# Weight slabs of a hybrid encoder layer: each takes the SBUF place that comes free first, and the tail's buffers move over dead values

## Chip, cores and metric

The kernel runs on all 8 cores of one Trainium2 chip. Each core computes 64 of the 512 tokens' outputs. The metric is the device time of the slowest core, in microseconds (us). Core numbers are those of the profile.

## What is computed

One layer with x of shape (1, 512, 1024) in float32: an RMSNorm, one wide input projection, three branches (HGRN2 recurrence, Mamba-2 SSD, cross-attention into 256 memory tokens), a gated merge and an output projection, then a SwiGLU feed-forward.

```python
h = rmsnorm(x, norm_mix_pre[l])
proj = h @ w_in[l]
(hq, hf, hi, hog, sz, sxbc, sdt, xq, gate_logits) = jnp.split(proj, split_pts, axis=-1)
y_hg = hgrn2_mixer(hq, hf, hi, hog, lb_all[l], hg_norm_w[l])
y_ssm = mamba2_mixer(sz, sxbc, sdt, conv_w[l], ...)
y_xa = memory_cross_attention(xq, rmsnorm(mem, norm_mem[l]), w_mem_kv[l])
merged = (gates[:, :, 0] * (y_hg @ w_br_hg[l]) + gates[:, :, 1] * (y_ssm @ w_br_ssm[l])
          + gates[:, :, 2] * (y_xa @ w_br_xa[l]))
x = x + rmsnorm(merged @ w_out[l], norm_mix_post[l])
h = rmsnorm(x, norm_ffn_pre[l])
g, u = jnp.split(h @ w_ffn_up[l], 2, axis=-1)
x = x + rmsnorm((jax.nn.silu(g) * u) @ w_ffn_down[l], norm_ffn_post[l])
```

## The kernel before

All weights come from DRAM as one stream of 234 slabs, numbered 0 to 233, each 128 partitions x 1024 float32 (512 KB). A slab is used once. The order of all work is the list `STEPS`, written out by hand; every engine walks through it and does its own part of each step, so TensorE (PE) uses the slabs in the order of the list. `("A", ...)` steps use one slab for all tokens, with three products on split values; `("B", ...)` steps use slabs for the core's own 64 tokens, mostly four of them, straight from the `raw` buffer (line L704). `("X", half, k)` steps are products of the HGRN2 scores with the tokens (L628), which use no slab. `("T", ...)` steps are transposes (L712).

SyncE (SP) issues the slabs' DMAs in the order of the stream, one after the other (`load(n)`, L533). Before each it waits until the SBUF place that the slab goes to is free, so a wait for one place holds up every slab behind it. The places are 14 of a ring (`RAW_RING`), one more at its end, and 26 that are lent later, when other buffers are dead: `FREED` lists after which slab or step which places are free (`("X", 1, 1)` frees the place at `("V", 0)`, for example). `MORE_RAW` gives for each entry of `FREED` the number of the slab that takes its first place, as (slab of the event) + 14 + (places lent so far) + 1. From this number on the new places stand at the head of the list of free ones; all others are taken in rotation. `LENT_UNTIL` and `TAIL_FIRST` say from which slab on a place isn't used any more because a buffer of the tail lies there.

For the last third of the stream this gives, by counting through the code: slabs 136 to 139 belong to `("B", "og", 1)`, 140 to 143 to `vi 0`, 144 to 147 to `vi 1`, 148 to 151 to `brssm 3`, 152 to 159 to `brhg`, 160 to 167 to `out`, 168 to 211 to the 11 units `up 0` to `up 10`, 212 to 233 to `down 0` to `down 4` (3, 5, 3, 6 and 5 slabs). The places that these slabs wait for are:

- 156 to 163: the eight places freed by the last `f` slab (135); 164 to 167: those of slabs 135 to 138; 168: the place of `own_st`, W, free since the last `own_st` unit (slab 139)
- 169 to 171: the three places freed by `("hgC", 3)`, a VectorE result (L1528)
- 172: the place freed by `("X", 0, 7)`; 173: that of slab 139; 174 to 176: those of slabs 140 to 142
- 177, 178, 179: the places freed by `("X", 1, 1)`, `("X", 1, 3)`, `("X", 1, 5)`; 180 and 181: the two freed by `("X", 1, 7)`
- 182, 183: those of slabs 143 and 144; 184, 185: those of slabs 148 and 149; 186, 187: the two freed by the last slab of `vi 1` (147); then the places of slabs 150, 151 and so on

After `("B", "out", 4)` comes the tail: residual, norm (`x2`), the 11 `up` units with SwiGLU, the `down` units, the last norm and the store. In the tail ScalarE (ACT) copies the upper half of a unit's bank to `btmp` (L974; L1210 for the residual part of `up`, the step `("uxe",)`), VectorE (DVE) adds the halves (L1307). PE may start unit u only when unit u-2 has been added (semaphore `b_evac`). `last_load` (L1191) issues on ACT's queue the DMA of the last norm's weights, `fpost_bc`, 256 KB by broadcast; its first reader is DVE at the end of `down 2` (L1319).

Of the kernel before, what the change touches and what calls it, by code (L numbers as in the profile page):

```python
# [20 lines left out]
ALU = mybir.AluOpType  # L21
# [24 lines left out]
FT = FF // P  # L46
# [15 lines left out]
COLS, _n = {}, 0  # L62
for _name, _w in (("lb0", KT), ("lb1", KT), ("hg", KT), ("conv", TAPS * CONVT), ("cb", CONVT),
# [40 lines left out]
    ("B", "vi", 1), ("hgQ", 1), ("hgN", 1), ("B", "brssm", 3), ("B", "brhg", 0), ("T", "hg", 1), ("lastload",), ("merge", "brssm", 3),  # L104
# [40 lines left out]
SLABS = []  # L145
# [18 lines left out]
LAST_SLAB = {key: n + slabs_of(*key) - 1 for key, n in FIRST_SLAB.items()}  # L164
NSLABS = len(SLABS)
# [24 lines left out]
SMALL, BANK_USE, _uses = {}, {}, {b: 0 for b in range(4, 8)}  # L190
# [21 lines left out]
FREED = [(OWN_DONE, None, (("W", 0),)),  # L212
         (None, ("sY", GROUPS - 1), (("G", 0), ("G", 4), ("G", 8), ("G", 12), ("AT", 8), ("FX", 0))),
         (LAST_F, None, tuple(("ACTS", a) for a in (0, 4, 8, 20, 24, 28)) + tuple(("HI", a) for a in (0, 4))),
         (None, ("hgC", XH - 1), (("KI", 8), ("KI", 12), ("Y", 16))),
         (None, ("X", 0, KT - 1), (("AT", 0),)),
         (None, ("X", 1, 1), (("V", 0),)),
         (None, ("X", 1, 3), (("V", 4),)),
         (None, ("X", 1, 5), (("V", 8),)),
         (None, ("X", 1, 7), (("V", 12), ("AT", 4))),  # L220
         (LAST_SLAB["vi", 1], None, (("KI", 0), ("KI", 4)))]


def freed_after(entry):
    return slabs_before(entry[1]) - 1 if entry[0] is None else entry[0]


FREED.sort(key=freed_after)
MORE_RAW, MORE_AT = [], []
for _slab, _step, _places in FREED:  # L230
    _first = freed_after((_slab, _step)) + RAW_RING + len(MORE_AT) + 1
    MORE_RAW.append((_first, len(_places), _slab, _step))
    MORE_AT += _places
RAW_SLOTS = RAW_RING + len(MORE_AT) + 1

TAIL_FIRST = {("G", 8): slabs_before(("B", "up", 0)), ("G", 0): slabs_before(("B", "up", 1)),
              ("G", 4): slabs_before(("B", "up", 1))}
LENT_UNTIL = {RAW_RING + _i: TAIL_FIRST[_place] for _i, _place in enumerate(MORE_AT) if _place in TAIL_FIRST}
SLOT, SLOT_BEFORE, SLOT_USE = [], [], []
_free, _last, _uses, _new = list(range(RAW_RING)) + [RAW_SLOTS - 1], {}, {}, RAW_RING  # L240
for _n in range(NSLABS):
    for _first, _count, _slab, _step in MORE_RAW:
        if _n == _first:
            _free = list(range(_new, _new + _count)) + _free
            _new += _count
    _free = [_s for _s in _free if _n < LENT_UNTIL.get(_s, NSLABS)]
    _s = _free.pop(0)
    _free.append(_s)
    SLOT.append(_s)
    SLOT_BEFORE.append(_last.get(_s))  # L250
    SLOT_USE.append(_uses.get(_s, 0))
    _last[_s], _uses[_s] = _n, _uses.get(_s, 0) + 1


SPLIT = [n for n in range(NSLABS) if SLABS[n][0] in ("f", "S")]
# [12 lines left out]
def layer(nc, x_in, x_own, pre_in, stream, wdt_in, cols_in, rows_in, valid_in, mem_in, memT_in, post_in, fpost_in, out):  # L268
    with ExitStack() as ctx:
# [19 lines left out]
        ACTS = HI + 4 * HI_RING  # L289
# [4 lines left out]
        r = Region(0, RAW)  # L294
# [30 lines left out]
        row_rs = r("row_rs", [OWN, 3])  # L325
# [51 lines left out]
        og = r("og", [OWN, D])  # L377
        zg = r("zg", [P, INNER])
        z, gate01 = zg[0:OWN, :], zg[OWN:P, :]
        y_tok, fpost_bc, post_bc = zg[0:OWN, 0:D], zg[0:OWN, 0:D], zg[0:OWN, D:2 * D]  # L380
        x_tok = q_tok
        seg = r("seg", [P, T])
        C_AT = (r.at - base) / KB
# [60 lines left out]
        r = Region(ACTS + 12, ACTS + 20)
        x2 = r("x2", [OWN, D])
        mg_st = r("mg_st", [P, KT, OWN])
        h2_st = r("h2_st", [P, KT, OWN])
        r = Region(G_AT, G_AT + 8)
        act_st = r("act_st", [P, FT, OWN])
        a_sig = [r(f"a_sig{i}", [OWN, 256]) for i in range(2)]  # L450
        r = Region(G_AT + 8, G_AT + 12)
        a_up = [r(f"a_up{i}", [OWN, 512]) for i in range(2)]
        up_x = a_up[1]
        row_junk = Region(OWN_AT, OWN_AT + 2)("row_junk", [OWN, 512])
        r = Region(OWN_AT, AT_AT - 2)
        a_tok = [r(f"a_tok{i}", [OWN, 256]) for i in range(2)]
        wo = r("wo", [OWN, D])
        r = Region(Y_AT, Y_AT + 8)
        dn = r("dn", [OWN, D])
        o_row = r("o_row", [OWN, D])  # L460

        bank = [ctx.enter_context(nc.psum_tensor(f"bank{b}", [P, 512], F32)) for b in range(8)]
        sems = {}
# [51 lines left out]
        @block.sync  # L515
        def _(sp):
            def load(n):
                if SLOT_BEFORE[n] is not None:

                    sp.wait_ge(sem("slab_used"), SLOT_BEFORE[n] + 1)  # L520
                for first, count, slab, step in MORE_RAW:
                    if n == first and slab is None:
                        if step[0] == "X":
                            sp.wait_ge(sem("ax"), KT * step[1] + step[2] + 1)
                        elif step[0] == "sY":
                            sp.wait_ge(sem("ysm"), GROUPS)
                        elif step[0] == "hgC":
                            sp.wait_ge(sem("hg_ki"), step[1] + 1)
                        else:
                            sp.wait_ge(sem("small"), SMALL[step] + 1)  # L530
                    elif n == first:
# [366 lines left out]
        def _(act):  # L898
# [365 lines left out]
        def _(dve):  # L1264
# [120 lines left out]
            def up_unit(u, c):  # L1385
                wait(dve, "a_ready", c - 1)
                if c == 1:
                    dve.wait_ge(sem("up_0"), 1)
                add_halves(u, a_up[c % 2][:]).then_inc(sem("b_evac"), 1)
                if c == 0:  # L1390

                    dve.wait_ge(sem("b_evac"), u + 1)
                    dve.wait_ge(sem("row_rs"), 1)
                    STT(a_up[0][:], a_up[0][:], row_rs[:, 0:1], up_x[:], ALU.mult, ALU.add).then_inc(sem("up_0"), 1)
                if c:
                    up_gate(c - 1)

            def up_residual():
                u = UNIT["ux", 0]
                add_halves(u, up_x[:]).then_inc(sem("b_evac"), 1)  # L1400

            def up_gate(c):
                dve.wait_ge(sem("up_sig"), c + 1)
# [445 lines left out]
```

## Time and profile before

| what | us |
|---|---|
| median of 2 runs | 504.57 (503.53 and 505.62) |
| the profiled execution's own time | 503.59 |
| its span, slowest core (core 2) | 501.5 |
| spans of the eight cores | 498.7 to 501.5 |

The time of the profiled execution is 2.1 us over the span of its slowest core. The profile counts microseconds from the first instruction of a core; the time is what the device takes from start to end.

### The profile page before, as it was taken

What the parts mean: (1) busy time and instruction counts of PE and PEld (TensorE: products, weight loads), DVE (VectorE), ACT (ScalarE), POOL (GpSimd) and SP (SyncE); (2) the same over time, 40 slices, a digit from 0 to 9 for tenths busy, and PEclk for the clock granted to TensorE, in tenths of its full rate; (3) what the DMA queues carried; (4) which work ended last, traced back from release to release, by engine and by line L of the source; (5) the groups of instructions that cost most, each with busy time, mean ns of one, the idle gap of its engine ahead of it and who ended that gap; (6) DMA issues with size and microseconds to landing.
All of it is one profiled execution on the core that took longest, in us unless ns stands there. A gap on an engine that the chain in (4) does not pass through costs nothing.

```text
span 501.5 us, 7000 instructions; the slowest of 8 cores (498.7 to 501.5 us)
## 1 busy us (share of the span) xinstructions
PE 486.4 (97%) x2560; PEld 306.2 (61%) x2560; DVE 265.6 (53%) x500; ACT 217.0 (43%) x374; POOL 80.5 (16%) x53
## 2 busy tenths in 40 slices
PE   6999999999999999999999999999999999999993
PEld 4685656666766586687765655666778853433341
DVE  2875588457655533964448637477651035533321
ACT  3733566224333625772232336854844323423311
POOL 2031132311311111131111212303000000000000
PEclk9999999999999999999999999999999999999997
DMA  8999778876668766535889998999899799999991
GB/s 220 351 333 327 219 239 245 251 224 191 189 194 273 232 187 208 146 110 163 250 255 296 320 305 246 308 337 347 258 301 336 260 269 319 339 344 325 320 338 55
DMA packets 39730, 130.78 MB, mean 261 GB/s; under 512 B 4305, under 2 KB 8657, under 8 KB 39442
## 3 DMA queue, kind: packets, MB, share of 16 engines
q1 hardware_dynamic: 35008, 125.36, 79.1%
q10 hardware_dynamic: 4690, 4.99, 3.5%
q8 instruction: 21, 0.34, 0.3%
q14 instruction: 11, 0.09, 0.1%
HBM read 130.07 MB, written 0.26 MB: 260 GB/s over the span
## 4 chain that ended last, share of the span: by engine, by line
PE 91%; DMA 4%; DVE 1%; ACT 1%; issue 1%; POOL 1%; DVEq 0%; POOLq 0%; ACTq 0%
PE bank L615 36%; PE bank L704 34%; DMA raw<-in_stream 4%; PE bank L628 4%; PE bank L712 2%; PE bank L817 2%; PE bank L838 2%; PE bank L828 1%; PE bank L872 1%; PE bank L855 1%; PE bank L831 1%; PE bank L769 1%; PE bank L840 1%; PE bank L757 1%; PE bank L763 1%; PE bank L778 1%
## 5 line engine op out<-in xcount | busy, mean ns | idle before, releaser
L583 POOL TENSOR_TENSOR w_lo<-raw,w_hi 128x1024 fp32r<-128x1024 f32 x31 | 77.6, 2503 | 263.8 <-ACT w_hi L908 263.8
L615 PE MATMUL bank<-h_hi,w_hi 128*128 128x512 f32 (+1 forms) x264 | 105.1, 398 | 0.0
L615 PE MATMUL bank<-h_lo,w_hi 128*128 128x512 f32 (+1 forms) x264 | 101.5, 384 | 0.0
L615 PE MATMUL bank<-h_hi,w_lo 128*128 128x512 f32 (+1 forms) x264 | 101.4, 384 | 0.0
L974 ACT ACTIVATE btmp<-bank 64x512 f32<-64x512 f32 (+1 forms) x52 | 29.9, 583 | 122.8 <-PE bank L704 122.2
L704 PE MATMUL bank<-raw,own_st 128*64 128x512 f32 (+1 forms) x288 | 73.0, 598 | 0.0
L615 PEld LDWEIGHTS bank<-h_hi,w_hi 128*128 128x128 f32 x264 | 49.6, 188 | 24.9 <-issue 14.7
L1294 DVE SCALAR_TENSOR_TENSOR cv<-xpad,cols,cv 128x512 f32<-128x512 f32 x72 | 56.1, 780 | 2.5
L615 PEld LDWEIGHTS bank<-h_hi,w_lo 128*128 128x128 f32 x264 | 49.6, 188 | 10.2
L615 PEld LDWEIGHTS bank<-h_lo,w_hi 128*128 128x128 f32 x264 | 49.7, 188 | 9.4 <-issue 0.5
L1292 DVE TENSOR_SCALAR cv<-xpad,cols 128x512 f32<-128x512 f32 x24 | 15.1, 629 | 74.4 <-ACT xpad L941 69.1
L915 ACT ACT_TABLE_LOAD x32 | 41.1, 1283 | 18.5 <-DVE dte L1538 4.2
L704 PEld LDWEIGHTS bank<-raw,own_st 128*64 128x64 f32 (+1 forms) x288 | 21.9, 139 | 37.3 <-issue 36.2
L941 ACT ACTIVATE xpad<-bank 128x512 f32<-128x512 f32 x24 | 14.3, 595 | 58.1 <-PE bank L615 58.0
L704 PE MATMUL bank<-raw,h_st 128*64 128x512 f32 x160 | 35.4, 595 | 0.0
L908 ACT ACTIVATE w_hi<-raw 128x1024 fp32r<-128x1024 f32 x32 | 33.7, 1052 | 0.2
L628 PE MATMUL bank<-AT,xt 128*128 128x256 f32 x128 | 28.9, 383 | 0.6 <-ACT sxt L966 0.6
L628 PEld LDWEIGHTS bank<-AT,xt 128*128 128x128 f32 x128 | 23.9, 190 | 5.4 <-ACT sxt L966 1.4
L704 PE MATMUL bank<-raw,act_st 128*64 128x256 f32 (+1 forms) x132 | 21.9, 481 | 2.4 <-DMA raw<-in_stream 2.4
L704 PEld LDWEIGHTS bank<-raw,h_st 128*64 128x64 f32 x160 | 11.7, 137 | 20.3 <-issue 20.1
L1307 DVE TENSOR_TENSOR a_up<-bank,btmp 64x512 f32<-64x512 f32 x12 | 8.2, 683 | 23.0 <-ACT btmp L974 22.8
L704 PEld LDWEIGHTS bank<-raw,act_st 128*64 128x64 f32 x132 | 9.4, 143 | 13.2 <-issue 6.3
(268 smaller groups left out, 567.1 us busy)
## 6 DMA issues: line engine op xcount, KB each, us to landing
raw<-in_stream SPq DMA_DIRECT2D x234, 512.0 KB, 10.0
h_tok<-in_x SPq DMA_DIRECT2D x4, 512.0 KB, 8.7
xt<-in_x ACTq DMA_DIRECT2D x4, 512.0 KB, 8.8
memT<-in_memT ACTq DMA_DIRECT2D x1, 1024.0 KB, 10.2
mem<-in_mem ACTq DMA_DIRECT2D x1, 1024.0 KB, 9.8
q_tok<-in_x_own ACTq DMA_DIRECT2D x1, 256.0 KB, 9.2
zg<-in_post ACTq DMA_DIRECT2D x1, 256.0 KB, 10.1
zg<-in_fpost ACTq DMA_DIRECT2D x1, 256.0 KB, 9.5
```

What stands on the lines that cost most here:

```text
L583: g.tensor_tensor(w_lo[SLOT[n]][:], raw[SLOT[n]][:], w_hi[ORDER[n] % HI_RING][:].bitcast(F32), ALU.subtract).then_inc(sem("lo_pool"), 1)
L615: last = mm(bank[use % 2][:, c], l[:, w], rr[:, k, c], start=k == 0 and j == 0, stop=k == KT - 1 and j == 2)
L628: last = mm(bank[use % 2][:, 0:4 * OWN], xt[:, k, t, :], AT[:, half, t].rearrange("p h t -> p (h t)"), start=t == 0, stop=t == TT - 1)
L704: last = mm(bank[2 + unit % 2][at, o0:o0 + width], st, raw[SLOT[n]][:, c0:c0 + width], start=first, stop=final)
L712: last = nc.tensor.transpose(bank[b][:, i * m:(i + 1) * m], tok[:, c0 + i * P:c0 + (i + 1) * P], ident[rowsl, rowsl])
L817: last = mm(bank[a][:, t * P + q * OWN:t * P + q * OWN + OWN], KI[:, b, q, t * P:(t + 1) * P], QT, start=True, stop=True)
L908: f(w_hi[ORDER[n] % HI_RING][:], raw[SLOT[n]][:], ACT.Copy).then_inc(sem("hi_ready"), 1)
L915: act.preload_act_table_set(name)
L941: ins = f(xpad[s % 2][:, 0:T], b[:], ACT.Copy)
L974: f(btmp[u % 2][dst, 0:w], bank[2 + u % 2][src, 0:w], ACT.Copy).then_inc(sem("b_tmp"), 1)
L1292: ch.step(TS(dst, x[:, 0:T], col("conv", 3 * CONVT + ct), col("cb", ct), ALU.mult, ALU.add))
L1294: last = STT(dst, x[:, d:d + T], col("conv", (3 - d) * CONVT + ct), dst, ALU.mult, ALU.add)
```

## The change

Four things change.

1. A slab takes the place that comes free first in the order of `STEPS` (`_free` holds for each place the step, and the slab in it, after which it is free; the smallest is taken). A wait for an event of `FREED` is made by the slab that first takes that place (`FIRST_WAIT`).
2. One more place is lent: `("ACTS", 16)`, after the last slab of `vi 0`. Of the places that the tail needed back, `("G", 8)` is kept to the end, `("G", 0)` is given back at `("B", "up", 4)` (slab 184) and `("G", 4)` at `("B", "down", 1)` (slab 215), before: slabs 168, 172 and 172.
3. The tail's buffers `x2`, `mg_st`, `h2_st`, `a_sig`, `a_up`, `up_x`, `dn`, `o_row` lie elsewhere: `x2` is computed in place over `x_tok`, `a_up` and `dn` lie in `zg`.
4. `fpost_bc` shares its place with `post_bc`, so `("lastload",)` moves from behind `("T", "hg", 1)` to behind `("x2",)` and waits for `x2`.

By counting through the changed code, slabs 125 to 130 take the six places of `("sY", 7)` and slab 124 that of slab 109 (before: 124 to 129, and 130 took that of 109). From slab 156 on the places waited for are now: 156 to 167 as before, 168 W; 169: that of slab 139; 170 to 172: the three of `("hgC", 3)`; 173: that of `("X", 0, 7)`; 174 to 176: those of slabs 140 to 142; 177 and 178: the new one and that of slab 143; 179, 180, 181: those of `("X", 1, 1)`, `("X", 1, 3)`, `("X", 1, 5)`; 182 and 183: those of `("X", 1, 7)`; 184, 185: those of slabs 144 and 145; 186 to 188: that of slab 147 and the two that it frees; 189 on: those of slabs 148, 149 and so on.

```diff
-    ("B", "vi", 1), ("hgQ", 1), ("hgN", 1), ("B", "brssm", 3), ("B", "brhg", 0), ("T", "hg", 1), ("lastload",), ("merge", "brssm", 3),
+    ("B", "vi", 1), ("hgQ", 1), ("hgN", 1), ("B", "brssm", 3), ("B", "brhg", 0), ("T", "hg", 1), ("merge", "brssm", 3),
...
-    ("ux", 0), ("T", "os", 0), ("T", "os", 1), ("x2",), ("ux", 1), ("upo",), ("T", "h2", 0), ("uxe",),
+    ("ux", 0), ("T", "os", 0), ("T", "os", 1), ("x2",), ("lastload",), ("ux", 1), ("upo",), ("T", "h2", 0), ("uxe",),
...
+         (LAST_SLAB["vi", 0], None, (("ACTS", 16),)),
          (LAST_SLAB["vi", 1], None, (("KI", 0), ("KI", 4)))]
...
+def use_key(n):
+
+    kind, c, j = SLABS[n]
+    return STEPS.index(("A" if kind in ("f", "S") else "B", kind, c)), j
+
+
+MORE_AT, FREE_KEY, FREE_BY = [], {}, {}
 for _slab, _step, _places in FREED:
...
+    for _place in _places:
+        _at = RAW_RING + len(MORE_AT)
+        FREE_KEY[_at], FREE_BY[_at] = use_key(_slab) if _step is None else (STEPS.index(_step), 9), (_slab, _step)
+        MORE_AT.append(_place)
...
+TAIL_FIRST = {("G", 0): slabs_before(("B", "up", 4)), ("G", 4): slabs_before(("B", "down", 1))}
...
 for _n in range(NSLABS):
-    for _first, _count, _slab, _step in MORE_RAW:
-        if _n == _first:
-            _free = list(range(_new, _new + _count)) + _free
-            _new += _count
-    _free = [_s for _s in _free if _n < LENT_UNTIL.get(_s, NSLABS)]
-    _s = _free.pop(0)
-    _free.append(_s)
+    _s = min((_at for _at in _free if _n < LENT_UNTIL.get(_at, NSLABS)), key=lambda at: _free[at])
+    assert _free[_s] < use_key(_n)
+    if _s not in _last and _s in FREE_BY:
+        FIRST_WAIT[_n] = FREE_BY[_s]
...
-        y_tok, fpost_bc, post_bc = zg[0:OWN, 0:D], zg[0:OWN, 0:D], zg[0:OWN, D:2 * D]
+        y_tok, fpost_bc, post_bc = zg[0:OWN, 0:D], zg[0:OWN, D:2 * D], zg[0:OWN, D:2 * D]
...
+        x2 = x_tok
+        mg_st = Region(ACTS + 12, ACTS + 14)("mg_st", [P, KT, OWN])
+        r = Region(ACTS + 14, ACTS + 16)
         a_sig = [r(f"a_sig{i}", [OWN, 256]) for i in range(2)]
+        h2_st = Region(C_AT + 2.125, C_AT + 4.125)("h2_st", [P, KT, OWN])
+        act_st = Region(G_AT, G_AT + 8)("act_st", [P, FT, OWN])
+        a_up = [zg[0:OWN, 512 * i:512 * i + 512] for i in range(2)]
+        dn, up_x = zg[0:OWN, 0:D], a_up[1]
...
+                if n in FIRST_WAIT:
+                    slab, step = FIRST_WAIT[n]
+                    if step is None:
                         sp.wait_ge(sem("slab_used"), slab + 1)
+                    elif step[0] == "X":
+                        sp.wait_ge(sem("ax"), KT * step[1] + step[2] + 1)
+                    elif step[0] == "sY":
+                        sp.wait_ge(sem("ysm"), GROUPS)
+                    else:
+                        sp.wait_ge(sem("hg_ki"), step[1] + 1)
...
             def last_load():
-                wait_small(act, ("T", "hg", 1))
+                act.wait_ge(sem("x2"), 2)
                 act.dma_start(fpost_bc, fpost_in.to_broadcast([OWN, D])).then_inc(sem("fpost_in"), 16)
```

## Rows read from the trace of the kernel before

**Rows 1.** The page: busy time, share of the span, instructions of TensorE
```profile
PE 486.4 (97%) x2560; PEld 306.2 (61%) x2560; DVE 265.6 (53%) x500; ACT 217.0 (43%) x374; POOL 80.5 (16%) x53
```
**Rows 2.** Spans of two of the cores
```profile
core 2: 501.5 us, clock 0.994
...
core 7: 500.8 us, clock 0.998
```
**Rows 3.** The chain that ended last: start, length, what
```profile
471.33 20.01 DMA raw<-in_stream
```
**Rows 4.** TensorE's last matmuls: start, length, work [idle before them]
```profile
491.38 3.40 PE L704 MATMUL bank<-raw,act_st 128*64 128x256 f32 x16 [1.53 <-DMA raw<-in_stream]
```
**Rows 5.** Weight loads in down 2, four records to a slab
```profile
478.19 0.14 PEld L704 LDWEIGHTS bank<-raw,act_st 128*64 128x64 f32 x2 [0.29 <-issue]
478.62 0.14 PEld L704 LDWEIGHTS bank<-raw,act_st 128*64 128x64 f32 x2 [0.28 <-issue]
```
**Rows 6.** ScalarE, core 2: ends of down 2, down 3 and down 4
```profile
480.61 0.59 ACT L974 ACTIVATE btmp<-bank 64x512 f32<-64x512 f32 x1 [7.17 <-PE bank L704]
485.79 0.38 ACT L974 ACTIVATE btmp<-bank 64x256 f32<-64x256 f32 x1 [4.59 <-PE bank L704]
...
494.88 0.38 ACT L974 ACTIVATE btmp<-bank 64x256 f32<-64x256 f32 x1 [7.48 <-PE bank L704]
```
**Rows 7.** ScalarE, core 7: ends of down 2 and down 4
```profile
481.35 0.59 ACT L974 ACTIVATE btmp<-bank 64x512 f32<-64x512 f32 x1 [7.16 <-PE bank L704]
...
494.21 0.38 ACT L974 ACTIVATE btmp<-bank 64x256 f32<-64x256 f32 x1 [5.37 <-PE bank L704]
```
**Rows 8.** Windows, core 2: each engine's busy time, granted clock, DMA share, GB/s
```profile
386.00:395.00 9.00, 8.81 (x45) 7.31 (x41) 1.81 (x5) 4.17 (x15) 0.00 (x0) 1.00 0.96 320
395.00:405.00 10.00, 9.78 (x97) 8.72 (x97) 0.42 (x1) 1.89 (x4) 0.00 (x0) 1.00 0.66 215
405.00:424.00 19.00, 18.53 (x100) 7.17 (x98) 9.99 (x23) 5.84 (x19) 0.00 (x0) 1.00 1.00 298
424.00:480.00 56.00, 56.00 (x280) 19.88 (x278) 22.09 (x46) 18.68 (x38) 0.00 (x0) 1.00 1.00 331
...
490.00:495.00 5.00, 3.40 (x16) 1.53 (x16) 0.00 (x0) 0.12 (x1) 0.00 (x0) 0.67 0.11 43
```
**Rows 9.** SP's waits from 384 to 402: us in total, times, longest
```profile
SPq L533 <- PE bank L628: 14.0, 4, 4.2
```
**Rows 10.** SP's one wait from 377 to 383
```profile
SPq L533 <- PE bank L628: 9.4, 1, 9.4
```
**Rows 11.** SP's issues of slabs: up to 382.1, up to 400.9, and the last 33
```profile
L533 SPq DMA_DIRECT2D raw<-in_stream x173: 327/328/3727, 1.7 to 382.0; - x173
...
L533 SPq DMA_DIRECT2D raw<-in_stream x181: 327/328/3727, 1.7 to 400.8; - x181
...
L533 SPq DMA_DIRECT2D raw<-in_stream x33: 470/1248/4182, 422.6 to 472.0; - x33
```
**Rows 12.** TensorE: the four slabs of vi 0, 16 records each
```profile
382.56 3.71 PE L704 MATMUL bank<-raw,sxt 128*64 128x128 f32 x64 [0.61 <-issue]
```
**Rows 13.** All engines from 431.5 to 433.7, around the step uxe
```profile
431.61 0.20 ACT L1228 ACTIVATE row_rs<-row_rs 64x1 f32<-64x1 f32 x1
...
431.72 0.58 ACT L1210 ACTIVATE btmp<-bank 64x512 f32<-64x512 f32 x1
...
432.56 0.68 DVE L1307 TENSOR_TENSOR a_up<-bank,btmp 64x512 f32<-64x512 f32 x1
...
433.39 0.65 PE L704 MATMUL bank<-raw,h_st 128*64 128x512 f32 x2
```
**Rows 14.** DMA issues on ScalarE's queue, ns min/median/max: last_load, and core 3's token loads
```profile
L1191 ACTq DMA_DIRECT2D zg<-in_fpost x1: 482/482/482, 410.6 to 410.6; - x1
...
L957 ACTq DMA_DIRECT2D xt<-in_x x4: 420/506/1726, 251.3 to 263.5; - x4
```
**Rows 15.** From issue to landing, us: the last 33 slabs
```profile
DMA to landing us min/median/max: 17.8/18.8/20.7
```

More of the change, by code:

```diff
@@ L220 @@
          (None, ("X", 1, 7), (("V", 12), ("AT", 4))),
+         (LAST_SLAB["vi", 0], None, (("ACTS", 16),)),
          (LAST_SLAB["vi", 1], None, (("KI", 0), ("KI", 4)))]
[L224 to L229, printed above, removed]
+def use_key(n):
+    kind, c, j = SLABS[n]
+    return STEPS.index(("A" if kind in ("f", "S") else "B", kind, c)), j
+MORE_AT, FREE_KEY, FREE_BY = [], {}, {}
 for _slab, _step, _places in FREED:
-    _first = freed_after((_slab, _step)) + RAW_RING + len(MORE_AT) + 1
-    MORE_RAW.append((_first, len(_places), _slab, _step))
-    MORE_AT += _places
+    for _place in _places:
+        _at = RAW_RING + len(MORE_AT)
+        FREE_KEY[_at], FREE_BY[_at] = use_key(_slab) if _step is None else (STEPS.index(_step), 9), (_slab, _step)
+        MORE_AT.append(_place)
@@ L234 @@
 RAW_SLOTS = RAW_RING + len(MORE_AT) + 1
-TAIL_FIRST = {("G", 8): slabs_before(("B", "up", 0)), ("G", 0): slabs_before(("B", "up", 1)),
-              ("G", 4): slabs_before(("B", "up", 1))}
+TAIL_FIRST = {("G", 0): slabs_before(("B", "up", 4)), ("G", 4): slabs_before(("B", "down", 1))}
 LENT_UNTIL = {RAW_RING + _i: TAIL_FIRST[_place] for _i, _place in enumerate(MORE_AT) if _place in TAIL_FIRST}
-SLOT, SLOT_BEFORE, SLOT_USE = [], [], []
-_free, _last, _uses, _new = list(range(RAW_RING)) + [RAW_SLOTS - 1], {}, {}, RAW_RING
+SLOT, SLOT_BEFORE, SLOT_USE, FIRST_WAIT = [], [], [], {}
@@ L241 @@
+_free = dict(FREE_KEY)
+_free.update({_at: (-1, _at) for _at in list(range(RAW_RING)) + [RAW_SLOTS - 1]})
+_last = {}
 for _n in range(NSLABS):
-    for _first, _count, _slab, _step in MORE_RAW:
-        if _n == _first:
-            _free = list(range(_new, _new + _count)) + _free
-            _new += _count
-    _free = [_s for _s in _free if _n < LENT_UNTIL.get(_s, NSLABS)]
-    _s = _free.pop(0)
-    _free.append(_s)
+    _s = min((_at for _at in _free if _n < LENT_UNTIL.get(_at, NSLABS)), key=lambda at: _free[at])
+    assert _free[_s] < use_key(_n)
+    if _s not in _last and _s in FREE_BY:
+        FIRST_WAIT[_n] = FREE_BY[_s]
@@ L249 @@
     SLOT.append(_s)
     SLOT_BEFORE.append(_last.get(_s))
-    SLOT_USE.append(_uses.get(_s, 0))
-    _last[_s], _uses[_s] = _n, _uses.get(_s, 0) + 1
+    SLOT_USE.append(SLOT.count(_s) - 1)
+    _last[_s], _free[_s] = _n, use_key(_n)
 SPLIT = [n for n in range(NSLABS) if SLABS[n][0] in ("f", "S")]
@@ L442, in layer @@
         assert len(raw) == RAW_SLOTS
[L444 to L449, printed above, removed]
+        x2 = x_tok
+        mg_st = Region(ACTS + 12, ACTS + 14)("mg_st", [P, KT, OWN])
+        r = Region(ACTS + 14, ACTS + 16)
         a_sig = [r(f"a_sig{i}", [OWN, 256]) for i in range(2)]
-        r = Region(G_AT + 8, G_AT + 12)
-        a_up = [r(f"a_up{i}", [OWN, 512]) for i in range(2)]
-        up_x = a_up[1]
+        h2_st = Region(C_AT + 2.125, C_AT + 4.125)("h2_st", [P, KT, OWN])
+        act_st = Region(G_AT, G_AT + 8)("act_st", [P, FT, OWN])
+        a_up = [zg[0:OWN, 512 * i:512 * i + 512] for i in range(2)]
+        dn, up_x = zg[0:OWN, 0:D], a_up[1]
         row_junk = Region(OWN_AT, OWN_AT + 2)("row_junk", [OWN, 512])
@@ L457, in layer @@
         wo = r("wo", [OWN, D])
-        r = Region(Y_AT, Y_AT + 8)
-        dn = r("dn", [OWN, D])
-        o_row = r("o_row", [OWN, D])
+        o_row = Region(Y_AT + 4, Y_AT + 8)("o_row", [OWN, D])
         bank = [ctx.enter_context(nc.psum_tensor(f"bank{b}", [P, 512], F32)) for b in range(8)]
@@ L520, in load @@
                     sp.wait_ge(sem("slab_used"), SLOT_BEFORE[n] + 1)
[L521 to L531, printed above, removed]
-                        sp.wait_ge(sem("slab_used"), slab + 1)
+                if n in FIRST_WAIT:
+                    slab, step = FIRST_WAIT[n]
+                    if step is None:
+                        sp.wait_ge(sem("slab_used"), slab + 1)
+                    elif step[0] == "X":
[4 more added lines that the diff above has]
+                        sp.wait_ge(sem("hg_ki"), step[1] + 1)
                 sp.dma_start(raw[SLOT[n]][:], stream[n]).then_inc(sem(f"raw_in{SLOT[n]}"), 16)
@@ L1388, in up_unit @@
                     dve.wait_ge(sem("up_0"), 1)
-                add_halves(u, a_up[c % 2][:]).then_inc(sem("b_evac"), 1)
+                add_halves(u, a_up[c % 2]).then_inc(sem("b_evac"), 1)
                 if c == 0:
@@ L1393, in up_unit @@
                     dve.wait_ge(sem("row_rs"), 1)
-                    STT(a_up[0][:], a_up[0][:], row_rs[:, 0:1], up_x[:], ALU.mult, ALU.add).then_inc(sem("up_0"), 1)
+                    STT(a_up[0], a_up[0], row_rs[:, 0:1], up_x, ALU.mult, ALU.add).then_inc(sem("up_0"), 1)
                 if c:
@@ L1399, in up_residual @@
                 u = UNIT["ux", 0]
-                add_halves(u, up_x[:]).then_inc(sem("b_evac"), 1)
+                add_halves(u, up_x).then_inc(sem("b_evac"), 1)
             def up_gate(c):
```

## Prediction

> **What bounds the kernel now.** I read the page first, then the chain that ended last, then the end of the trace engine by engine, and last the transfers in windows of time. TensorE is busy for 97% of the span [rows 1], so at most a few us can be won without less work on it. The chain shows where: it is a chain of matmuls until 471.3, then 20.0 us of one slab's DMA, then the last matmuls [rows 3]. The reader is to see that the weights arrive too late only at the very end. There TensorE idles 1.53 us before its last 16 matmuls, and those take 3.40 us at a granted clock whose mean is 0.67 in that window, so part of them ran at the lower of its two levels, 1.2 instead of 2.4 GHz, after the idling [rows 4, 8]. Unhindered, four weight loads, one slab, go by in 0.86 us (0.43 for two [rows 5]).
>
> What the stall costs comes from ScalarE's copies, each of which starts when TensorE has ended a unit. On core 2 `down 3` ends at 485.79 and `down 4`, five slabs, at 494.88 [rows 6]. Five slabs at full pace are 4.30, so it could end at 490.09: the stall costs 4.79. From `down 2` to `down 4` full pace would be 494.88 - 480.61 - 4.79 = 9.48.
>
> Why do the slabs come late? From 424 to 480 the DMA share is 1.00 at 331 GB/s [rows 8], 1.58 us for a slab of 524 KB, against 0.86 that TensorE takes. The stream is drained faster than it is filled, and what saves it is the stock built up before. A slab then lands 18 to 21 us after its issue, all of it queueing [rows 15]: the end is set by when the DMA engines began to be full. They were not full from 395 to 405: share 0.66, 215 GB/s [rows 8]. SP was waiting for "PE L628", the X steps: four waits, 14.0 us [rows 9], and one of 9.4 just before [rows 10]. With only one place granted at each X step, the queue ran dry.
>
> **Part 1, the order of places.** Missing bytes in the 10 us are (331 - 215) x 10 = 1160 KB, 3.5 us of transfer at 331. From 405 to 424, (331 - 298) x 19 = 627 KB are missing too, 1.9 us, and 0.3 from 386 to 395 [rows 8]. What can the new order fill? Up to 382.0 SP had issued 173 slabs, up to 400.8 181 [rows 11], so the wait for `("X", 1, 7)` was made by slab 180. In the changed order slab 182 makes it. Slabs 169 (the place of 139, free before `X` began), 177 and 178 (the new place and that of slab 143, both free when `vi 0` is done, at 386.3 [rows 12]) no longer stand behind X steps. So two more slabs, 1.05 MB or 3.2 us of transfer, are queued when 400.8 comes. After that the new order takes the places of slabs 144 to 147 at once, where the old one took only 144's and then waited for slab 148. So I expect the hole of 3.5 us filled but for a few tenths, and of the 1.9 behind it an unknown part: the stream's end comes 3.2 to 5.7 earlier.
>
> How much is needed? Slab 232 landed at 471.33 + 20.01 = 491.3 [rows 3]; at full pace TensorE wants it at 490.09 - 2 x 0.86 = 488.4, so 2.9 earlier, and 0.3 more for the slab behind it. 3.2 to 5.7 covers it. Once TensorE doesn't wait, more DMA gains nothing. On core 2 the gain is 4.79. On core 7 `down 2` ends at 481.35 and full pace would give 481.35 + 9.48 = 490.83 instead of 494.21 [rows 7]: 3.38. Its span of 500.8 becomes 497.4, core 2's 501.5 becomes 496.7 [rows 2]; core 7 is now the slowest. What is late next is TensorE itself.
>
> Waits move, none is added: SP's queue holds only slab loads and the final store, so behind each wait stand slabs alone. The early shift (slab 124 goes before the `sY` wait, the other five behind it) ends at slab 156, which waits for slab 135 in both. I book nothing: TensorE isn't on a DMA wait there, since the chain has a DMA only at the end; the bound is nothing on both sides.
>
> The trace has 331 GB/s with the queue full [rows 8]. The Trainium skill (HBM Reference, Specifications) states about 358 GB/s for each core when both cores of an HBM domain stream; as an estimate from that, a slab takes 1.46 us, and the stream would end some 5 us sooner still over 45 slabs, which changes nothing once TensorE is the bound. The same rule speaks against the change too: a share that the neighbour uses can't be had by issuing sooner.
>
> **Part 2, returned places.** `("G", 8)`, `("G", 0)` and `("G", 4)` stay longer in the tail, one more is new. In the tail the queue is full (SP's issues take 1.25 us in the median there, up to 4.18 [rows 11], which I read as a full queue), so more places buy nothing. Zero; if the queue weren't full they would help, never harm.
>
> **Part 3, buffers.** The same instructions on other addresses of the same partitions: x2 in place, `a_up` and `dn` in `zg`. Zero on all engines; the reads of the old values come before on the same engine.
>
> **Part 4, `last_load`.** Its issue took 0.48 at 410.6 [rows 14]. Leaving there I book at nothing (at most 0.48 gained). It now stands on ScalarE between the rsqrt of `x2` (ends 431.81) and the copy of `uxe`, and behind it queue that copy, DVE's addition and TensorE's `up 1`. Copy ends 432.30, addition 432.56 to 433.24, first matmul of `up 1` 433.39 [rows 13]: hardly any slack. With 0.48 more the copy ends at 432.78, the addition at about 433.5, the matmul starts at 433.6 or 433.7: 0.26 lost on TensorE, which counts in full now. The bounds: 0.2 with the shortest issue of 0.42, 1.5 with the longest of ScalarE's, 1.73 [rows 14]; a gain is excluded, since work is only added ahead of the copy. I take 0.26 as the same transfer took 0.48. It lands far ahead of its reader at 481, even at 20 us.
>
> **Sum.** 497.4 + 0.26 = 497.7 for core 7; plus 503.59 - 501.5 = 2.1 around the span gives 499.8 for the profiled execution, 3.8 less. That execution lies 1.0 below the median of the runs, 504.57; less 3.8 this is 500.8. I forecast the middle, 500.3.
>
> **Rivals.** (a) Part of the DMA time is regained: after the dry stretch the rate was only 298 [rows 8], perhaps from all cores starting at once, and this may just come earlier. With one slab, 1.6 us, regained the time is 504.57 - 1.6 = 503.0, with two 501.4; say 502.3. For it: the missing bytes behind the hole. Against: 1.05 MB are there to move in any case. (b) No change, 504.4: the bandwidth is the chip's and the bytes come no sooner. Against it, 215 GB/s at a share of 0.66 is a dry queue. Beside it stands that the order isn't what I counted; the code leaves little room. (c) ScalarE's DMA issue costs its longest, 1.5 on TensorE: 501.6. (d) Slower: the issue at 431.8 meets the full DMA queue and blocks ScalarE as SP is held up, up to 4.18 [rows 11]. It decides from an issue of 4.1 + 0.2 = 4.3 on; at 6 us the time is about 506. Against it: ScalarE's queue is another one. The Trainium skill (DMA: Bandwidth & Descriptors, Queues, rings and completion order) says that SP and ScalarE own a ring each on the same 16 engines, served in turn; by that the issue needn't wait behind SP's slabs. The longest in the trace, 1.73, agrees in part.
>
> **Chances.** Forecast 0.68, (a) 0.14, (b) 0.08, (c) 0.06, (d) 0.04. The range leaves out (b) and (d): 503.6 above; below, the stall gone, nothing lost on ScalarE and the lower of the runs as base give 503.53 - 4.1 - 0.5 = 498.9. A measurement tells 2%, 10 us, from no change; only 4.8 us of stall exist, so faster by more has 0.01, slower by more, a far end of (d), 0.02.
>
> **What would show it.** Right: SP's waits on L628 shorter from 384 to 402; DMA share over 0.9 from 395 to 405; no DMA in the chain's end; `down 4` 4.3 us after `down 3`; `up 1` some 0.3 later after `x2`. Wrong: idle time of TensorE in `down 4` still there, or a gap at 433.

## The result, and the profile after

Compared with the kernel before on the same chips, the changed kernel takes 0.9955 of the time, with a 95% interval of 0.994 to 0.997. That is 2.3 us less (1.5 to 3.0) than 504.19, the median of all its executions, so about 501.9. The profiled execution took 501.83 us. In many executions some pairs of cores ran at a mean granted clock of 0.94 or lower and took 22 us more or longer still, whichever kernel ran; all span and stall numbers here take only the other cores, those above 0.985, which I call undisturbed, and the times given for runs only executions in which all eight were. Those have a mean of 504.0 for the kernel before (11) and 501.8 for the changed one (8).

The spans of the profiled execution, first the page's line on TensorE, then two of its cores:

```profile
PE 484.5 (97%) x2560; PEld 305.7 (61%) x2560; DVE 265.8 (53%) x500; ACT 217.5 (44%) x374; POOL 80.4 (16%) x53
```
```profile
core 2: 497.4 us, clock 0.999
...
core 7: 499.8 us, clock 0.992
```

The other six lie between 495.7 and 497.4. Core 2 fell by 4.1 [rows 2], core 7 by only 1.0. The mean of the eight fell from 500.11 to 497.20.

**The transfers.** The windows of core 2 (busy time of PE, PEld, DVE, ACT, POOL, granted clock, DMA share, GB/s), against [rows 8]:

```profile
386.00:395.00 9.00, 8.81 (x49) 7.36 (x46) 1.82 (x5) 4.17 (x15) 0.00 (x0) 1.00 0.98 333
395.00:405.00 10.00, 9.78 (x93) 8.67 (x93) 0.42 (x1) 1.90 (x4) 0.00 (x0) 1.00 0.85 312
405.00:424.00 19.00, 18.53 (x105) 7.45 (x102) 9.93 (x22) 5.56 (x19) 0.00 (x0) 1.00 1.00 312
424.00:480.00 56.00, 55.88 (x278) 19.78 (x274) 22.15 (x46) 19.07 (x39) 0.00 (x0) 1.00 1.00 330
...
490.00:495.00 5.00, 0.66 (x8) 0.14 (x2) 2.24 (x4) 1.39 (x5) 0.00 (x0) 1.00 0.02 6
```

The reader is to see where bytes were gained: (312 - 215) x 10 = 970 KB in the dry stretch, (312 - 298) x 19 = 266 KB behind it and (333 - 320) x 9 = 117 KB ahead of it, together 1.35 MB or 4.1 us at 331 GB/s. Behind 424 the rate is what it was: the bytes were moved earlier, not faster. Core 2 is on the high side. The landing of each slab in the traces gives all eight cores: slab 232 landed on the mean 10.2 us behind the end of `down 2` before, and lands 6.6 behind it after, 3.7 earlier (4.4 on core 2). From 395 to 405 the mean rate of the eight rose from 209 to 305 GB/s, from 405 to 424 only from 308 to 316. In the last window TensorE is nearly done and at full clock, where before it stalled and ran at 0.67.

SP's issues of slabs up to 401.2 (ns least, median, most; from first to last), then its waits from 384 to 402 and its one wait from 377 to 383, against [rows 9 to 11]:

```profile
L528 SPq DMA_DIRECT2D raw<-in_stream x183: 327/328/4278, 1.7 to 401.1; - x183
```
```profile
SPq L528 <- PE bank L623: 11.6, 4, 3.6
```
```profile
SPq L528 <- PE bank L623: 9.1, 1, 9.1
```

The wait for the last X step is again followed by one slab, at 401.1, but that slab is number 182 and not 180: two more are in the queue by then. The waits are only 2.4 us shorter, since they end when TensorE has done the step; what changed is how much was handed over ahead of them.

**The end.** ScalarE's copies on core 2 and core 7, which start when `down 2`, `down 3` and `down 4` end, against [rows 6, 7]:

```profile
481.27 0.59 ACT L969 ACTIVATE btmp<-bank 64x512 f32<-64x512 f32 x1 [7.17 <-PE bank L699]
486.45 0.38 ACT L969 ACTIVATE btmp<-bank 64x256 f32<-64x256 f32 x1 [4.59 <-PE bank L699]
...
490.77 0.38 ACT L969 ACTIVATE btmp<-bank 64x256 f32<-64x256 f32 x1 [2.70 <-PE bank L699]
```
```profile
483.66 0.59 ACT L969 ACTIVATE btmp<-bank 64x512 f32<-64x512 f32 x1 [7.17 <-PE bank L699]
...
493.17 0.38 ACT L969 ACTIVATE btmp<-bank 64x256 f32<-64x256 f32 x1 [2.70 <-PE bank L699]
```

From `down 3` to `down 4` core 2 takes 4.32 where it took 9.09. I call stall the time from the last slab of `down 2` to the last of `down 4` less the full pace of 9.44 (eleven slabs of 0.858). By core it was 3.46, 3.31, 4.83, 3.17, 2.42, 4.17, 2.89 and 3.42 (mean 3.46), and is 0.06, 0.33, 0.06, 0.06, 0.52, 0.22, 0.06 and 0.06 (mean 0.17). Core 2's 4.83, the largest, has a reason of its own: from 490 to 495 its granted clock was 0.67 [rows 8], which is 1.6 us lost, while on the other seven cores the clock stayed at 1.00 to the end of `down 4`. Without it core 2 would have 3.2. The chain that ended last has no DMA at the end any more. Its longest DMA piece stands at the start, on core 7 (start, length, what):

```profile
4.89 15.16 DMA raw<-in_stream
```

**`uxe` and `up 1`.** All engines of core 2 around the moved `last_load`, against [rows 13, 14]:

```profile
432.00 0.20 ACT L1223 ACTIVATE row_rs<-row_rs 64x1 f32<-64x1 f32 x1
432.00 0.48 ACTq L1186 DMA_DIRECT2D zg<-in_fpost  x1
...
432.59 0.59 ACT L1205 ACTIVATE btmp<-bank 64x512 f32<-64x512 f32 x1 [0.39 <-issue]
...
433.22 0.68 DVE L1302 TENSOR_TENSOR zg<-bank,btmp 64x512 f32<-64x512 f32 x1 [0.43 <-ACT btmp L1205]
...
434.05 1.04 PE L699 MATMUL bank<-raw,h_st 128*64 128x512 f32 x3
```

From the start of the last rsqrt step to the first matmul of `up 1` it was 433.39 - 431.61 = 1.78 and is 2.05. From the last slab of `up 0` to the last of `up 3` it is 10.64 on all eight cores, where it was 10.35. ScalarE's issue took 0.48 to 0.51 on all eight, while SP's longest issue from 424 on was 3.5 to 4.3 by core.

**What is late now on core 7.** TensorE at the start (start, length, work, idle before), core 7, and the granted clock of the window 20 to 25 on core 7 and on core 0:

```profile
16.87 1.09 PE L764 MATMUL bank<-ident,h_tok 128*128 128x128 f32 x8
20.10 3.01 PE L699 MATMUL bank<-raw,own_st 128*96 128x512 f32 x4 [2.13 <-DMA raw<-in_stream]
22.91 1.71 PE L764 MATMUL bank<-ident,h_tok 128*128 128x128 f32 x8
24.45 1.88 PE L699 MATMUL bank<-raw,own_st 128*96 128x512 f32 x4
```
```profile
20.00:25.00 5.00, 4.90 (x14) 2.74 (x15) 1.72 (x2) 0.38 (x2) 0.00 (x0) 0.66 0.99 324
```
```profile
20.00:25.00 5.00, 5.00 (x34) 3.96 (x33) 4.01 (x6) 2.85 (x5) 1.52 (x1) 1.00 1.00 324
```

Slab 2 comes 2.13 us too late here, and after this idling the next four matmuls take 3.01 instead of 1.88, the eight after them 1.71 instead of 1.04 to 1.09: the granted clock of the window is 0.66, so part of it ran at 1.2 GHz. Core 7 uses slab 7 at 48.9, core 0 at 45.1, and that 3.8 is never made up: from slab 7 to the end nearly every core takes 450.8 and its stall. That is why `down 2` ends at 483.66 on core 7 where it ended at 481.35 [rows 7].

### The profile page after: what moved, and what is told of

Same layout as the page of the kernel before. It is cut to its first block, busy times and chain, and to the rows that moved or that the text cites. A ratio compares the mean times of both kernels' runs of the same rounds, so it can differ in the third digit from the quotient of the medians.

```text
span 499.8 us, 7000 instructions; the slowest of 8 cores (495.7 to 499.8 us)
## 1 busy us (share of the span) xinstructions
PE 484.5 (97%) x2560; PEld 305.7 (61%) x2560; DVE 265.8 (53%) x500; ACT 217.5 (44%) x374; POOL 80.4 (16%) x53
## 4 chain that ended last, share of the span: by engine, by line
PE 91%; DMA 3%; DVE 2%; ACT 2%; issue 1%; SPq 1%; DVEq 0%; ACTq 0%
PE bank L610 36%; PE bank L699 36%; PE bank L623 4%; DMA raw<-in_stream 3%; PE bank L707 2%; PE bank L812 2%; PE bank L833 2%; PE bank L823 1%; PE bank L867 1%; PE bank L850 1%; PE bank L826 1%; PE bank L835 1%; PE bank L773 1%; DVE G L1516 0%; ACT btmp L969 0%
## 5 line engine op out<-in xcount | busy, mean ns | idle before, releaser
L699 PE MATMUL bank<-raw,own_st 128*64 128x512 f32 (+1 forms) x288 | 74.1, 602 | 2.5 <-DMA raw<-in_stream 2.1
L610 PEld LDWEIGHTS bank<-h_hi,w_lo 128*128 128x128 f32 x264 | 49.6, 188 | 10.2
L1302 DVE TENSOR_TENSOR zg<-bank,btmp 64x512 f32<-64x512 f32 (+1 forms) x25 | 16.6, 663 | 49.0 <-ACT btmp L969 48.3
L699 PE MATMUL bank<-raw,act_st 128*64 128x256 f32 (+1 forms) x132 | 19.6, 452 | 0.0
L919 ACT ACTIVATE cv<-cv 128x512 f32<-128x512 f32 x24 | 15.0, 624 | 3.4 <-DVE cv L1289 3.3
## 6 DMA issues: line engine op xcount, KB each, us to landing
zg<-in_post ACTq DMA_DIRECT2D x1, 256.0 KB, 11.6
```

Source lines behind the costliest of these rows:

```text
L610: last = mm(bank[use % 2][:, c], l[:, w], rr[:, k, c], start=k == 0 and j == 0, stop=k == KT - 1 and j == 2)
L699: last = mm(bank[2 + unit % 2][at, o0:o0 + width], st, raw[SLOT[n]][:, c0:c0 + width], start=first, stop=final)
L919: return f(dst, src, ACT.Silu, **scaled)
```

## The experiments

In the numbers below, the mean span is that of all undisturbed cores of all executions of a kernel, with their count; the stall is from the profiled cores among them. One core's stall is known to 0.1 us, but cores of one kernel differ by up to 2 or 3, so the mean matters. Repeats show how far means can be trusted: the kernel before gave mean spans of 499.87 (28 cores, beside e1 to e4), 499.63 (22, e5), 499.55 (50, beside e5 to e8) and 499.58 (74, beside e9, e10 and e12), the changed kernel 497.62 (100) and 497.23 (36, e8).

**Which part does it?** e1 is the kernel before with the new rule alone: old places, old buffers, `last_load` where it was.

```
-    _s = _free.pop(0)
-    _free.append(_s)
+    _s = min((_at for _at in _free if _n < LENT_UNTIL.get(_at, NSLABS)), key=lambda at: _free[at])
...
-TAIL_FIRST = {("G", 0): slabs_before(("B", "up", 4)), ("G", 4): slabs_before(("B", "down", 1))}
+TAIL_FIRST = {("G", 8): slabs_before(("B", "up", 0)), ("G", 0): slabs_before(("B", "up", 1)),
+              ("G", 4): slabs_before(("B", "up", 1))}
```

(The second hunk is against the changed kernel.)

> The kernel before with the new rule for places alone: no extra place, the tail's buffers, the returned places and last_load as before. Theory A (the end is set by how many slabs SP has handed over when the X steps end): counted from the code, slab 181 makes the wait for X 1 7, one more than before and one less than in the changed kernel. One slab is 1.6 us of transfer, so the stall of down 4, 3.5 us in the mean of the cores before and 0.2 in the changed kernel, is some 1.5 to 2.1 here, and the mean span is 1.5 below that of before, 498.6. Theory B (the tail has a deeper stock because places are returned later and one is added): nothing of it is in here, so the stall stays 3.5 and the time does not move.

Measured: mean span 498.32 (24 cores), one undisturbed execution at 501.49, stall 0.88 on the two undisturbed profiled cores. The stall is smaller than the 1.5 to 2.1 expected. DMA from 395 to 405 was at 205 and 336 GB/s on these two. The first is no better than before, and that core still stalls only 0.82: it had received more ahead of this window, and slab 184 landed 70.3 us ahead of the end of `down 2`, where before it was 67.6 on the mean and after it is 71.6. (The second core was 3 us late, so the window cuts its work elsewhere.) So the rate in one window doesn't tell a core's stall; what has landed by the end of the stretch is nearer to it. The order alone takes away most of the stall, but not all.

e2 is the other half: the changed kernel with the old rule, so places, buffers and `last_load` are those of after.

```
-    _s = min((_at for _at in _free if _n < LENT_UNTIL.get(_at, NSLABS)), key=lambda at: _free[at])
...
+    _s = _free.pop(0)
+    _free.append(_s)
...
```

> The changed kernel with the old rule for places: extra place, later returns, moved buffers and last_load as changed. Theory A: slab 180 makes the wait for X 1 7 as before, so the hole from 395 to 405 stays; only from 402 on do places come sooner (that of slab 144, 145 and on instead of 148), worth at most 1 us. Stall of down 4 in the mean of the cores 2.5 to 3.5, and the 0.3 us of last_load on ScalarE are still lost at up 1: mean span 499.3 to 500.3, time as before within 0.5. Theory B: stall gone, mean span 497.2 as in the changed kernel.

Measured: mean span 499.70 (24 cores), stall 2.69 on six cores (1.76 to 3.51). Core 5, whose span is 500.3, in the window of the dry stretch and in ScalarE's copies at the end:

```profile
395.00:405.00 10.00, 9.78 (x96) 8.62 (x97) 0.42 (x1) 1.90 (x4) 0.00 (x0) 1.00 0.62 203
```
```profile
480.79 0.59 ACT L970 ACTIVATE btmp<-bank 64x512 f32<-64x512 f32 x1 [7.17 <-PE bank L700]
485.97 0.38 ACT L970 ACTIVATE btmp<-bank 64x256 f32<-64x256 f32 x1 [4.59 <-PE bank L700]
...
493.68 0.38 ACT L970 ACTIVATE btmp<-bank 64x256 f32<-64x256 f32 x1 [6.10 <-PE bank L700]
```

The hole is there (0.62, 203 GB/s), and so is the stall: 6.10 of idling ahead of the last copy where after has 2.70. Against the kernel before beside it the mean span is 0.2 less, and the stall of 2.69 is 0.5 to 0.8 under before's; what places and buffers are worth without the order is half a us, of which `last_load` takes 0.3 back. The rival that they bring the gain falls.

**What is the new place worth, and the later return?** e10 is the changed kernel without the new place, e9 the changed kernel that gives places back as early as before.

```
-         (LAST_SLAB["vi", 0], None, (("ACTS", 16),)),
```

> The changed kernel without the new place ACTS 16. Theory A: slab 181 makes the wait for X 1 7, one lead less, as in the run with the new order alone; the stall of down 4 is 0.8 to 1.8 us in the mean of undisturbed cores and the mean span 0.5 to 1.3 longer than the changed kernel's, 498.0 to 498.6. Rival: the place is one of over forty and the order alone does it, then the stall is below 0.6 and the span as in the changed kernel.

Measured: ratio to the kernel before 0.9958 (0.9942 to 0.9974); times 501.22, 500.9, 501.57, 500.4; mean span 498.08 (38 cores); stall 1.24 on eight cores (0.68 to 1.79). From 395 to 405 the eight cores had a share of 0.66 to 0.79 and 236 to 267 GB/s. Core 4:

```profile
479.98 0.59 ACT L968 ACTIVATE btmp<-bank 64x512 f32<-64x512 f32 x1 [7.17 <-PE bank L698]
485.16 0.38 ACT L968 ACTIVATE btmp<-bank 64x256 f32<-64x256 f32 x1 [4.58 <-PE bank L698]
...
491.06 0.38 ACT L968 ACTIVATE btmp<-bank 64x256 f32<-64x256 f32 x1 [4.28 <-PE bank L698]
```

Its idling before the last copy, 4.28, lies between after's 2.70 and e2's 6.10. In the stall the new place is worth about one us on the mean, in the mean span 0.5 to 0.9 against the two runs of after and 1.1 against e9, which ran beside it; in the time of the kernel it can't be told from nothing.

```
-TAIL_FIRST = {("G", 0): slabs_before(("B", "up", 4)), ("G", 4): slabs_before(("B", "down", 1))}
+TAIL_FIRST = {("G", 8): slabs_before(("B", "up", 0)), ("G", 0): slabs_before(("B", "up", 1)),
+              ("G", 4): slabs_before(("B", "up", 1))}
```

> The changed kernel with the three G places given back as early as before (slabs 168, 172 and 172 instead of never, 184 and 215). Theory A: up to slab 185 every slab waits for what it waits for in the changed kernel; what comes later meets a full queue, so nothing moves: stall of down 4 0.2 to 0.6 us in the mean of undisturbed cores, mean span within 0.3 of the changed kernel's, 497.2 to 497.6. Theory B (the later return matters): the stall is back by 1 us or more and the mean span is over 498.2.

Measured: 501.22 and 500.17; mean span 497.00 (40 cores); stall 0.26 on eight cores, the largest 1.14. The later return is worth nothing.

The runs so far, by how many slabs more than before are handed over ahead of the wait for `("X", 1, 7)`: none, stall 3.3 (the kernel before) and 2.7 (e2); one, 0.9 (e1) and 1.24 (e10); two, 0.2 to 0.3 (after, e8 below, e9) and 0.3 to 0.6 in e3, e4, e7 and e12 below. The first slab takes about 2 us, the second 0.7 to 1.0, since most of the stall is then gone. The landing of slab 232 behind the end of `down 2` shows the steps without this floor: 10.1 us in the two runs of the kernel before, 8.1 in e10, 6.5 in the two of after, so 2.0 for the first slab and 1.6 for the second.

**What does `last_load` cost?** e3 is the changed kernel with `last_load` two chunks later, behind `up 2`. The rival to a price of the issue was that the moved buffers cost the 0.3.

```
-    ... ("x2",), ("lastload",), ("ux", 1), ...
+    ... ("x2",), ("ux", 1), ...
...
+    if _c == 2:
+        STEPS.append(("lastload",))
```

> The changed kernel with the step lastload behind up 2 instead of behind x2. My theory: the DMA issue on ScalarE ahead of the copy of uxe costs 0.3 us at the start of up 1 on every core (from the last slab of up 0 to the last of up 3 10.64 us instead of 10.34); behind up 2 nobody waits for it, so that stretch is 10.34 again and the mean span is 0.3 lower, 496.9. Rival: the 0.3 comes from the moved buffers (x2 in place, a_up in zg), then it stays at 10.64.

Measured: from `up 0` to `up 3` 10.35 again; mean span 497.05 (26 cores), one undisturbed execution at 500.31; stall 0.47 on four cores. ScalarE and TensorE on core 1:

```profile
431.37 0.58 ACT L1207 ACTIVATE btmp<-bank 64x512 f32<-64x512 f32 x1
...
433.05 1.94 PE L701 MATMUL bank<-raw,h_st 128*64 128x512 f32 x8
```

The copy follows at once, and TensorE is back to the distance of before, 1.68 behind the copy's start [rows 13: 433.39 - 431.72 = 1.67]. The whole 0.3 is the issue on ScalarE; the moved buffers cost nothing.

**What does the start cost?** The changed kernel with slab 2 issued ahead of the first slab of `S 0`, as e4, and the same edit of the kernel before, as e6:

```
-            for n in (FIRST_SLAB["S", 0], 2, 3):
+            for n in (2, FIRST_SLAB["S", 0], 3):
```

> The changed kernel with SP's loads at the start in the order 2, first S slab, 3 instead of first S slab, 2, 3. Theory C (the slowest core of the changed kernel is the one on which slab 2 landed late, core 7 at 20.1 us, 2.1 us of waiting and then matmuls at the lower clock, and nothing later makes up for it): the wait on slab 2 at 18 to 20 us disappears on all cores, slab 7 is used at 45 to 46 us on all cores, and the slowest core is within 1.2 us of the mean instead of 2.6; the time falls by 1 to 2 us against the changed kernel, to a ratio of 0.992 to 0.994 against before. Rival: the wait only moves to the first S slab, which then lands later and is wanted by ScalarE at 19 us; then the spread and the time stay.

Measured: mean span 496.81 (26 cores), the longest 499.2; none of the eight profiled cores waits for slab 2; stall 0.57 on two cores. The wait is gone, but the slowest core is still 2.4 above the mean, not within the 1.2 expected, and no execution had all eight cores undisturbed, so the time expected was not tested. TensorE on core 0:

```profile
17.30 1.09 PE L764 MATMUL bank<-ident,h_tok 128*128 128x128 f32 x8
18.23 1.88 PE L699 MATMUL bank<-raw,own_st 128*96 128x512 f32 x4
```

e5 is the kernel before, unchanged, run to see whether a late start is made up there: its tail waits for transfers, so a core that comes late might stall less.

> The kernel before, unchanged, for a second profile of eight cores, because the first one may be a lucky draw. Theory C: what I took for the start of the kernel before (at most 0.9 us of waiting on slab 2) is a matter of chance, the same in both kernels; here some core waits 1 to 3 us on slab 2 near 20 us, its span is longer by that and the time of clean executions is 504 rather than 503.5. Rival D: the kernel before makes up for a late start in the tail (the late core finds the DMA less crowded), then the stall of down 4 is smaller, below 2.5 us, on cores whose slab 7 is used late.

Measured: 502.71; mean span 499.63 (22 cores). The time is not the 504 expected. Core 0 waited 1.70 us for slab 2, used slab 7 at 47.24 and ended at 500.4; core 5, with a stall of 4.35, was later still, at 500.9. TensorE on core 0:

```profile
17.30 1.09 PE L769 MATMUL bank<-ident,h_tok 128*128 128x128 f32 x8
20.09 1.96 PE L704 MATMUL bank<-raw,own_st 128*96 128x512 f32 x4 [1.70 <-DMA raw<-in_stream]
```

Over the 20 undisturbed profiled cores in the order of before (8 of the kernel before, 4 of e5, 8 of e6), the stall doesn't fall with a later slab 7: the slope is +0.47 us per us, with much scatter. The two latest of them, core 0 of e5 and core 7 of the kernel before, have stalls of 2.75 and 3.42 where the mean is 3.2. So nothing shows that a late start is made up before. So the wait for slab 2 is no work of the change; it falls on some core of either kernel.

> The kernel before with SP's loads at the start in the order 2, first S slab, 3, as in the run on the changed kernel. Theory C: the wait on slab 2 goes, the stall of down 4 stays (3.0 to 3.5 us in the mean), and the mean span of undisturbed cores falls by the same 0.8 us as it did for the changed kernel (497.6 to 496.8), from 499.9 to 499.1. Rival D: the tail had made up for it, the mean stays at 499.7 to 499.9.

Measured: 502.39; mean span 499.39 (24 cores); no wait for slab 2, stall 2.97. The swap leaves the stall alone, as it should, but took only 0.2 off the mean span, less than was expected of it.

**Both together.** e7 is the changed kernel with the edits of e3 and of e4, e12 the same kernel once more.

> The changed kernel with both: lastload behind up 2 and the loads at the start swapped. If the two are independent, as I think: 0.3 from up 1 and 0.8 from the start, mean span of undisturbed cores 496.5, slowest of clean executions 497.5 to 498, so a time of 499.6 to 500.1 and a ratio to before of 0.990 to 0.992. Rival: what is left of the stall in down 4 (0.2 to 0.8 us) grows by what the other places give, since the DMA stream and not TensorE then sets the end; then the mean stays at 496.8 or above.

> The changed kernel with lastload behind up 2 and the two loads at the start swapped, once more, for an interval. From the first time: mean span of undisturbed cores 496.4, clean executions 499.1 to 500.3, ratio to before 0.992 to 0.995. Rival: the first result (40 cores) was lucky, and the time is that of the changed kernel, 0.9955.

Measured: e7 500.08, 499.11 and 500.24, ratio 0.9945 (0.9922 to 0.9967); mean span 496.43 (40 cores), the longest 498.2. e12 499.27, 500.94 and 499.98, ratio 0.9939 (0.9921 to 0.9957), mean span 496.66 (54 cores). This version lies some 3 us below the kernel before in both runs, and the two mean spans lie 0.6 to 1.2 below the two of after; against after the ratios' intervals overlap, so only the spans separate those two. The mean span of e7 is the 496.5 expected; its ratio is not the 0.990 to 0.992. In e7 core 4 had 495.6 and core 5 498.0:

```profile
core 4: 495.6 us, clock 0.997
core 5: 498.0 us, clock 0.997
```

Core 5 still has a stall of 1.56, so a rest of it comes back now and then. What dry stretch is left is an earlier one, on core 4 from 355 to 361, where slab 156 waits for the place of slab 135:

```profile
355.00:361.00 6.00, 6.00 (x41) 4.29 (x41) 3.69 (x11) 5.16 (x7) 0.00 (x0) 1.00 0.48 175
```

e8 is the changed kernel, unchanged, beside e7.

> The changed kernel, unchanged, beside the others on the same chip. Theory C: mean span of undisturbed cores 497.6, from slab 7 to the end 450.8 us on each core unless down 4 stalls, and 1 to 3 us of waiting on slab 2 near 20 us on the slowest core. Rival: if cores of this chip show no wait on slab 2 and the spans still scatter by more than 1 us, the scatter comes from somewhere else.

Measured: 500.37; mean span 497.23 (36 cores); stall 0.06 to 0.12 on five of the six undisturbed cores and 1.35 on core 3; waits of 0.97 and 1.32 for slab 2 on two cores. Means are nearly those of the first runs of after. But the slowest undisturbed core, core 3 at 498.3, did not wait for slab 2, as I had expected of it: it is slowest by its stall. Either of the two can make the slowest core.

## Why the prediction was right and where it was wrong

- **Bound and cause: shown.** The stall of `down 4` came from too few slabs handed over up to some 405 us, and that from slabs that stood behind X steps. With the order undone the hole and the stall come back (e2), with the order alone most of the stall goes (e1). That the hole from 395 to 405 is the measure of it holds on the mean, not on each core (core 0 of e1).
- **Two more slabs, 3.2 to 5.7 us of transfer: right,** with 4.1 from the windows of core 2, and 3.7 from the landing of slab 232 on the mean of eight cores. That the new place is one of the two is what e10 shows. The share I had asked for between 395 and 405, over 0.9, was reached on three cores only: it is 0.85 to 0.94, and 0.85 on core 2, since SP still waits 11.6 us there. It was a bad sign to name: what matters is the bytes ahead of the waits.
- **Behind the hole, an unknown part: small.** The rate there rose from 298 to 312 on core 2, 0.8 of 1.9 us, and by 8 GB/s on the mean of eight, 0.4 us. With one slab a stall of about 1 us stays (e1, e10), with two it is 0.2 to 0.3, so the need was near my 3.2.
- **Returned places zero: right** (e9). **Buffers zero: right** (e3: 10.35 again).
- **`last_load` 0.26: right,** 0.29 measured, and with e3 it is shown to be the issue. Rivals (c) and (d) fall: it took 0.48 to 0.51 on eight cores, while SP's longest from 424 on was 3.5 to 4.3. The rule of the Trainium skill (DMA: Bandwidth & Descriptors, Queues, rings and completion order), that SP and ScalarE have rings of their own, agrees with that.
- **Rival (b)** falls too: on the mean of eight cores, all streaming at once, the rate from 395 to 405 rose from 209 to 305 GB/s, so the bytes did come sooner.
- **Rival (a),** part of the DMA time regained, gave 502.3, nearer to the 501.9 measured than my 500.3, but not by its mechanism: the stall is gone from most cores.
- **The step that failed is the Sum.** I took 3.8 us off, and 2.3 (1.5 to 3.0) came. The sum took the slowest core of one execution and removed its stall. First, that core was an extreme: 4.83 on core 2 is the largest stall of 20 undisturbed profiled cores in that order, whose mean is 3.2, and core 2 is the only one of the 20 whose clock fell in the stall, which made 1.6 of it. The prediction had read the 0.67 and the 3.40 us of the last matmuls, but did not set the clock's part of the 4.79 apart, though no other core had it. Without the lower clock its span would be 499.9, and core 5's 501.0 the longest. For the eight cores of that execution the steps themselves give 3.46 - 0.26 = 3.2, and 2.9 came (500.11 to 497.20). Second, I assumed that after the stall nothing else sets the slowest core, "What is late next is TensorE itself". But the start is late on one core or another: core 7 waited 2.13 for slab 2 and lost 3.8 by it, against 0.85 at most in the execution of before. Its span became 499.8 where I had 497.4 + 0.26 = 497.7, and that 2.1 is the miss of the profiled execution, 501.83 against 499.8. The other seven end at 497.4 at most. Third, the stall isn't zero but 0.2 to 0.3 on the mean and up to 1.35 on single cores (e8).
- **What stays open.** From the stalls the mean span should fall by 3.3 - 0.2 - 0.3 = 2.8. On the profiled cores it does: 499.9 on the 12 undisturbed ones of before and e5, 497.1 on the 14 of after and e8. On each of them the span is the time of slab 7, plus a stretch that is the same within 0.1 us for one kernel and 0.3 longer with `last_load` moved, plus the stall. But over all 174 cores of the kernel before (499.6) and 136 of after (497.5) the mean fell by 2.1. So the other 0.7 lies between the profiled executions and the rest, whose stalls aren't known; it may be the scatter of so few profiles. Nor is it shown why slab 2 lands at 16.2 us on one core and at 20.1 on another, nor why the swap took 0.7 off the mean span of after and 0.2 off that of before.

## What to carry to other kernels

Where a stream is drained faster than it is filled at the end, the end is set by the last stretch in which the DMA queue ran dry. Count the transfers that are handed over ahead of the wait that blocks there: each one more is worth about one transfer time, here 1.6 us (2.0 and 1.6 measured at the last slabs), until compute is the bound. Places should be waited for in the order in which they come free. And when the metric is the slowest of several cores, work out a change on every core of the profile and then ask what else makes one core late; the slowest core's own stall overstates the gain. Split that stall, too, into what was waited and what the lower clock cost.

## What the runs showed of the hardware

- What held up SP's issues did not hold up ScalarE's: on core 2 SP's slab issues took 1.44 us in the median from 424 on and up to 3.68, while ScalarE's issue of 256 KB at 432.0 took 0.48 and landed in 9.0 us, where slabs of 512 KB issued by SP took 18.1 to 21.2.
- After the dry stretch the rate stayed below that of later, at a share of 1.00: 298 and 312 GB/s on core 2, before and after, from 405 to 424 against 331 and 330 behind it (308 and 316 against 330 and 328 on the mean of eight cores).
- A wait of 2.13 us at the start cost 3.8, the second half of it by the clock. After a wait of 2.78 (e1, core 1) the same four matmuls took 3.36, after one of 1.70 (e5) 1.96, nearly their 1.88. At the end of the kernel before, core 2's clock fell after 0.47, 0.37 and 1.53 us of idling between 486.8 and 491.4; on core 0 of e6, with 0.64 and 1.49, it stayed at 1.00.
